# Two-block transformer on one core: products wait by bank instead of by stage

## What was changed

Waits on `took_a` and `took_v` are set by the banks that the next products write. `products` can leave out its wait at the start (`resumed`) and keeps the one inside, which looks two pairs back. The second token-major sets wait for the count from before the first set, and cross attention's two sets use banks 4 and 5, then 6 and 7, where they used 4 and 5, then 0 and 1. The second half of the feed-forward begins with banks 4 to 7 and waits for the last pairs of the first half only ahead of banks 0 and 2. Cross attention's scores start when the copies of queries and keys are out, and the wait for the values comes ahead of the first transposes. The products themselves are the same.

```diff
--- before.py
+++ after.py
@@ -515,10 +515,11 @@
                                       k == 0, k == KC - 1)
                 return last
 
-            def products(st, slab, ticket, step, pairs, split_base, act_h=xh, act_l=xl, w=T):
-
-                pe.wait_ge(took_a, ticket)
-                pe.wait_ge(took_v, ticket)
+            def products(st, slab, ticket, step, pairs, split_base, act_h=xh, act_l=xl, w=T, resumed=False):
+
+                if not resumed:
+                    pe.wait_ge(took_a, ticket)
+                    pe.wait_ge(took_v, ticket)
                 if split_base is not None:
                     pe.wait_ge(S["xl"], split_base + 1)
 
@@ -585,7 +586,7 @@
 
             def front(st):
                 token_major(st["slab"], st["took"], 4, xh, xl, TT, T, st["xl"] - KC)
-                token_major(st["slab"] + 4, st["took"] + 1, 0, xh, xl, TT, VG, None)
+                token_major(st["slab"] + 4, st["took"], 0, xh, xl, TT, VG, None)
                 chunk0 = st["slab"] + 8
 
                 def chunk(j, ks):
@@ -899,11 +900,13 @@
                 products(st, st["slab"], st["took"], st["prod"], NF, st["xl"] - KC)
 
             def ffn_out(st):
-                pe.wait_ge(took_a, st["took"])
-                pe.wait_ge(took_v, st["took"])
 
                 def one(slab, k_h, k_l, first):
-                    for o in range(KC):
+                    for o in (4, 5, 6, 7, 0, 1, 2, 3):
+                        if first and o < 4 and o % 2 == 0:
+
+                            pe.wait_ge(took_a, st["took"] - 1 + o // 2)
+                            pe.wait_ge(took_v, st["took"] - 1 + o // 2)
                         a, b = tile_of(slab, o)
                         last = passes(bank[o][:], a, b, k_h, k_l, first, False)
                     last.then_inc(prod, 1)
@@ -930,7 +933,7 @@
             def da_project(st):
                 products(st, st["slab"], st["took"], st["prod"], 8, st["xl"] - KC)
                 for half in range(2):
-                    token_major(st["slab"] + 16 + 4 * half, st["took"] + 8 + half, 4 - 4 * half, xh, xl, TT, T, None)
+                    token_major(st["slab"] + 16 + 4 * half, st["took"] + 8 * half, 4 - 4 * half, xh, xl, TT, T, None)
 
             def da_rope(st):
                 pe.wait_ge(took_a, st["took"])
@@ -972,13 +975,14 @@
             def xa_project(st):
                 products(st, st["slab"], st["took"], st["prod"], 4, st["xl"] - KC)
                 pe.wait_ge(S["msplit"], st["msplit"] + 2)
-                products(st, st["slab"] + 8, st["took"] + 4, st["prod"] + 4, 4, None, mh, ml, MEM)
+                products(st, st["slab"] + 8, st["took"] + 4, st["prod"] + 4, 4, None, mh, ml, MEM, resumed=True)
                 for half in range(2):
-                    token_major(st["slab"] + 16 + 4 * half, st["took"] + 8 + half, 4 * (1 - half), mh, ml, MT, T, None)
+                    token_major(st["slab"] + 16 + 4 * half, st["took"], 4 + 2 * half, mh, ml, MT, T, None)
 
             def xa(st):
-                pe.wait_ge(took_a, st["took"])
-                pe.wait_ge(took_v, st["took"])
+                tiles_left = 1 if st["layer"] else 2
+                pe.wait_ge(took_a, st["took"] - tiles_left)
+                pe.wait_ge(took_v, st["took"] - tiles_left)
 
                 def score_unit(hd):
                     for t in range(TT):
@@ -1002,6 +1006,9 @@
                 for hd in range(4):
                     if hd < 3:
                         score_unit(hd + 1)
+                    if hd == 0:
+                        pe.wait_ge(took_a, st["took"])
+                        pe.wait_ge(took_v, st["took"])
                     for tiles in ((0, 1), (2, 3)):
                         transposes(st, hd, lambda t, k: xpa[:, hd % 2, t, k * P:(k + 1) * P], lambda t: MT, tiles)
                         if hd and tiles[0] == 0:
@@ -1029,7 +1036,7 @@
 
             def xa_rest(st):
                 products(st, st["slab"], st["took"], st["prod"], 4, st["xl"] - KC)
-                token_major(st["slab"] + 8, st["took"] + 4, 4, mh, ml, MT, T, None)
+                token_major(st["slab"] + 8, st["took"], 4, mh, ml, MT, T, None)
 
             pe.wait_ge(consts_made, 3)
             does = dict(rms=rms, ln=rms, front=front, nsa=nsa, w_out=w_out, pg=pg, ffn_in=ffn_in, ffn_out=ffn_out,
@@ -1474,7 +1481,7 @@
                 copy_pairs(st, st["slab"], st["took"], st["prod"], 4, xq)
                 copy_pairs(st, st["slab"] + 8, st["took"] + 4, st["prod"] + 4, 4, xk, MEM)
                 for half in range(2):
-                    copy_tiles(st["slab"] + 16 + 4 * half, st["prod"] + 8 + 4 * half, 4 * (1 - half), MT,
+                    copy_tiles(st["slab"] + 16 + 4 * half, st["prod"] + 8 + 4 * half, 4 + 2 * half, MT,
                                xv[:, :, 512 * half:512 * half + 512], T)
 
             def xa(st):
@@ -1998,7 +2005,7 @@
                 copy_pairs(st["prod"], 4, xq)
                 copy_pairs(st["prod"] + 4, 4, xk, MEM)
                 for half in range(2):
-                    copy_tiles(st["prod"] + 8 + 4 * half, 4 * (1 - half), MT, xv[:, :, 512 * half:512 * half + 512], T)
+                    copy_tiles(st["prod"] + 8 + 4 * half, 4 + 2 * half, MT, xv[:, :, 512 * half:512 * half + 512], T)
 
             def xa_rest(st):
                 copy_pairs(st["prod"], 4, xq)
```

## The program it belongs to

```python
def swiglu_ffn(x, w_in, w_out):
    h = x @ w_in                          # 1024 -> 2 x 2816
    g, u = jnp.split(h, 2, axis=-1)
    return (jax.nn.silu(g) * u) @ w_out   # 2816 -> 1024
...
    for i in range(DEPTH):                # DEPTH = 2
        x = layer_norm(a * x + 0.5 * swiglu_ffn(x, ffn_w_in[i, 0], ffn_w_out[i, 0]), ...)
        h = diff_attention(...) if i == 0 else pool_mixer(...)
        x = layer_norm(a * x + h, ...)
        x = layer_norm(a * x + memory_cross_attention(x, mem, xa_wq[i], xa_wkv[i], xa_wo[i]), ...)
        x = layer_norm(a * x + 0.5 * swiglu_ffn(x, ffn_w_in[i, 1], ffn_w_out[i, 1]), ...)
```

## Where the time went without the edit

| | before |
|---|---|
| timed, median of 3 (lowest to highest) | 3454.52 us (3448.89 to 3455.54) |
| the profiled execution's own time | 3436.58 us |
| its span | 3434.8 us |
| mean granted TensorE clock | 0.955 |
| granted clock in the four feed-forward stages of the second block (1082 to 1450, 2044 to 2395, 2421 to 2770, 3051 to 3405 us) | 0.99, 1.00, 1.00, 1.00 |
| TensorE matmul busy | 3133.0 us (91%) |
| GpSimd, one low part of a slab (L366) | 2501 ns, 464 times |
| ScalarE, one high part of a slab (L1061) | 1046 ns, 464 times |
| ScalarE, table load ahead of cross attention's exponentials (at 1937.76 us) | 1.28 us |
| ScalarE, copy of one bank of the values of the memory (at 1937.17 us) | 0.58 us |
| TensorE, products of one slab of the memory's values (casts of L1061 at 1933.39 and 1936.21 us wait for them) | 2.8 us |
| TensorE, one matmul of 256 columns in the feed-forward (L497, L499, L501) | 279 ns |

### One profiled run, no edit

The page is one execution under the profiler, slowest core; times in us unless marked ns, Lnnn a source line. Parts: engine busy times, 40 slices in busy tenths (PEclk is TensorE's granted clock), DMA queues, the critical chain, the costliest instruction groups (busy, mean ns, idle before and its releaser), DMA issues.

```text
span 3434.8 us, 58832 instructions
## 1 busy us (share of the span) xinstructions
PE 3133.0 (91%) x24246; PEld 2855.9 (83%) x24246; DVE 1201.1 (35%) x2047; ACT 1107.8 (32%) x1823; POOL 1381.2 (40%) x667
## 2 busy tenths in 40 slices
PE   5999898999888999998788889999999977899997
PEld 5987487987578999987358789999899966789997
DVE  2434742444743111122853251111312075341103
ACT  3223633222633222231443342222322133342222
POOL 4433144443133444355104444443544443244442
PEclk9999899999899999999889999999999998999999
DMA  4212012212011222222002212222222231122221
GB/s 165 78 41 71 7 62 93 81 44 74 13 50 66 95 98 99 79 91 79 1 13 98 99 62 98 96 100 80 87 97 94 102 117 49 56 79 98 98 96 51
DMA packets 72086, 262.16 MB, mean 76 GB/s; under 512 B 7920, under 2 KB 8560, under 8 KB 70800
## 3 DMA queue, kind: packets, MB, share of 16 engines
q1 hardware_dynamic: 70048, 250.32, 21.6%
q10 hardware_dynamic: 1904, 9.94, 0.8%
HBM read 258.13 MB, written 2.10 MB: 76 GB/s over the span
## 4 chain that ended last, share of the span: by engine, by line
PE 83%; DVE 11%; ACT 3%; issue 2%; POOL 0%; DMA 0%; SPq 0%; DVEq 0%; ACTq 0%; POOLq 0%
PE bank L497 24%; PE bank L499 23%; PE bank L501 23%; PE bank L620 1%; PE bank L807 1%; PE bank L839 1%; PE bank L823 1%; DVE s L1560 1%; PE bank L997 1%; ACT wh L1061 1%; PE bank L583 1%; DVE small L1793 1%; PE bank L671 1%; PE bank L988 1%; PE bank L877 1%
## 5 line engine op out<-in xcount | busy, mean ns | idle before, releaser
L366 POOL TENSOR_TENSOR wl<-raw,wh 128x1024 fp32r<-128x1024 f32 x464 | 1154.2, 2501 | 1911.6 <-ACT wh L1061 1911.6
L497 PE MATMUL bank<-xh,wh 128*128 128x256 f32 x5120 | 1034.5, 284 | 78.6 <-POOL xl L380 57.3
L499 PE MATMUL bank<-xl,wh 128*128 128x256 f32 x5120 | 1017.6, 281 | 0.0
L501 PE MATMUL bank<-xh,wl 128*128 128x256 f32 x5120 | 1015.8, 280 | 0.0
L497 PEld LDWEIGHTS bank<-xh,wh 128*128 128x128 f32 x5120 | 791.8, 192 | 104.9 <-issue 102.7
L1061 ACT CAST wh<-raw 128x1024 fp32r<-128x1024 f32 x464 | 471.0, 1046 | 1132.6 <-PE bank L501 1086.9
L499 PEld LDWEIGHTS bank<-xl,wh 128*128 128x128 f32 x5120 | 790.6, 192 | 0.0
L501 PEld LDWEIGHTS bank<-xh,wl 128*128 128x128 f32 x5120 | 788.0, 191 | 0.0
L497 PE MATMUL bank<-hh,wh 128*128 (+1 forms) x1408 | 277.9, 279 | 5.8 <-ACT sg L1391 5.8
L501 PE MATMUL bank<-hh,wl 128*128 (+1 forms) x1408 | 277.7, 279 | 0.0
L499 PE MATMUL bank<-hl,wh 128*128 (+1 forms) x1408 | 277.6, 279 | 0.0
(11 more groups left out here) (324 smaller groups left out, 3454.7 us busy)
## 6 DMA issues: line engine op xcount, KB each, us to landing
raw<-in_slabs SPq DMA_DIRECT2D x464, 512.0 KB, 3.2
h<-in_x_t SPq DMA_DIRECT2D x1, 2048.0 KB, 8.5
w1v<-in_w ACTq DMA_DIRECT2D x2, 1024.0 KB, 4.8
side<-in_pp_w ACTq DMA_DIRECT2D x2, 1024.0 KB, 4.9
xm<-in_mem_t ACTq DMA_DIRECT2D x2, 1024.0 KB, 4.7
out<-h SPq DMA_DIRECT2D x8, 256.0 KB, 2.0
side<-in_w SPq DMA_DIRECT2D x1, 1024.0 KB, 14.5
vt<-in_p_t ACTq DMA_DIRECT2D x2, 512.0 KB, 5.9
```

Of the source, the lines that this page charges most:

```text
L366: nc.gpsimd.tensor_tensor(wl[:, n % RING, :], raw[:, n % RING, :], wh[:, n % RING, :], A.subtract).then_inc(w_low, 1)
L497: nc.tensor.matmul(dst[:, c], high_l, high_r[:, c], start=first and n == 0, stop=False)
L499: nc.tensor.matmul(dst[:, c], high_l, low_r[:, c], start=False, stop=False)
L501: out = nc.tensor.matmul(dst[:, c], low_l, high_r[:, c], start=False, stop=last and n == len(parts) - 1)
```

## Timing with the edit

The edit saved 1.2% of the run time.

The changed kernel took 3403.98 us (median of 4, 3393.23 to 3418.81), the kernel before 3451.7 us in the same comparison (median of 4, 3444.82 to 3455.54). The ratio is 0.9875, with a 95% interval of 0.985 to 0.990: 47.7 us by the medians, 35 to 52 us by the interval. The prediction was 3429 us, between 3419 and 3440. The direction was right, the size was not.

What follows compares the result with a forecast made beforehand. The prediction took TensorE, busy for 91% of the span, to bound the kernel. Listed waits of 28.0 us less 1.0 and 1.2 us gave about 25.8 us of gain, so 3429 us, between 3419 and 3440.

Steps and rivals of the forecast that it cites:

- all 28.0 us are on the chain: Seams of feed-forward, front stages, differential attention's projection and cross attention: TensorE's listed waits, 28.0 us, all delay the kernel.
- 2.2 us of idle time that would come back: Two discounts: 1.0 us for weights of the memory products, 1.2 us before cross attention's first exponentials.
- The first exponential of cross attention: Scores start 1.6 us earlier, but bank copy and 1.28 us table load precede the exponential: 0.6 us lost, twice.
- Waits for weights: Memory products: slabs come every 2.5 us behind a 1.0 us cast, against 2.8 us of TensorE; 1 us back.
- the feed-forward loses nothing: Feed-forward seams: four of eight banks are free, each holding TensorE about 1.7 us, longer than the longest wait; no loss.
- The other side: Feed-forward stages: without pauses, clock falls 1% (14 us) and weight waits appear, ending about 3465 us; chance of slower 0.02.

Runs made afterwards that it cites:

- the second (43.7 us): The changed kernel timed again without any edit, against the kernel before on one chip: 3393.25 us (median of 6), ratio 0.989 (0.9856 to 0.9923).

## Looking back

### Why the prediction was right in direction and too small

Main cause: TensorE bounds these stages, and 14 of its pauses between runs of products went. They were listed at 28.0 us in the trace, but cost 38 us; the forecast counted the listed time alone, less 2.2 us. The 38 us are the difference with one chance part taken out. In every execution the matmuls of 256 columns start either 113.3 ns apart (narrow) or 117.8 ns (wide), at an equal granted clock, and two executions of one kernel differ in how many are wide. Taking 4.5 ns for each wide one off the span leaves 3408.8 and 3407.8 us in two traces of the kernel before and 3371.7 and 3368.1 us in two of the changed kernel. The next table shows the same by stretches, between the starts of the same matmuls and without the wide spacings. Listed are the waits that the change removes. The columns are single traces in us: the old waits in two of the kernel before and one of the changed kernel with the waits of that stretch put back, the new waits in the other traces of the changed kernel and its variants.

```
stretch                                  listed    old waits              new waits                        saved
token-major sets, layer 0, front        4.5 in   39.6 39.3 39.2         35.6 35.4 35.6 36.8 35.8            3.5
token-major sets, layer 1, front         both    38.9 40.0 40.0         36.5 36.1 35.7 36.8 36.1            3.4
differential attention's projection        4.8   142.6 142.7 143.4      135.0 135.9 135.9 135.8 136.1       7.2
cross attention, layer 0                   8.7   128.3 131.0 129.2      117.9 118.0 117.7 116.9 116.8      12.0
cross attention, layer 1                   4.2   89.2 87.4 89.1         83.6 82.9 82.9 81.9 82.1            5.9
four feed-forward stages                   5.8   1502.1 1504.1 1504.2   1498.0 1497.6 1497.4 1498.6         5.6
sum                                       28.0                                                             37.6
```

With parts of the old waits put back into the changed kernel, the time without wide spacings rose in each case: by 5.6 us with the feed-forward's four waits, by 11.9 us with cross attention's six, and by 14.0 us with the other four, those of the token-major sets in the front stages and the differential attention. Together that is 31.5 us, 6 us less than the table, as the stretches outside of cross attention were about 6 us quicker in the one trace with its waits put back.

1. **The pauses lie on the path and their waits go.** The prediction said that all 28.0 us are on the chain, as nothing else holds TensorE there. Right: none of these waits is in the trace after, and at these seams only 0.7 us of waits for weights are new.

2. **The step that failed: a pause was priced at its listed wait.** The forecast took 25.8 us, the listed 28.0 us less 2.2 us of idle time that would come back. Two costs of a pause are not in the listed time. With 38.4 us in place of 25.8 the forecast would have been about 3416 us, already below its own range.
   - Half clock behind it. The trace before granted 1.2 GHz instead of 2.4 GHz for 6.8 us, from 1882.8 us, at the end of the pause of 3.1 us between query and memory products. There (columns: stretch, length, busy us of PE, PEld, DVE, ACT, POOL, granted clock, DMA share, GB/s):

```profile
1840.00:1880.00 40.00, 40.00 (x356) 40.00 (x355) 5.67 (x6) 11.92 (x14) 18.19 (x9) 1.00 0.24 79
1880.00:1890.00 10.00, 6.92 (x36) 6.75 (x35) 0.69 (x1) 2.47 (x3) 4.67 (x2) 0.66 0.32 105
```

   and the same seam in the changed kernel, where the run goes on:

```profile
1828.00:1868.00 40.00, 40.00 (x353) 40.00 (x352) 5.48 (x6) 11.74 (x14) 18.05 (x9) 0.99 0.23 79
1868.00:1878.00 10.00, 9.21 (x80) 9.04 (x80) 1.11 (x2) 4.75 (x6) 6.84 (x3) 1.00 0.29 104
```

   A granted clock of 0.66 in the one and 1.00 in the other. Behind that pause the matmuls of the kernel before started 0.21 us apart (1883.79 and 1884.00 us):

```profile
1883.44 0.55 PE L497 MATMUL bank<-mh,wh 128*128 128x256 f32 x1 [3.08 <-ACT xq L1142]
1883.79 0.42 PE L499 MATMUL bank<-ml,wh 128*128 128x256 f32 x1
1884.00 0.41 PE L501 MATMUL bank<-mh,wl 128*128 128x256 f32 x1
```

   The Trainium skill, "TensorE: Matmul & The Clock Gate", section "Back-to-back issue gap", gives N/1.2 ns for an isolated gap between matmuls of N columns at the lower clock, an estimate of 213 ns for 256; the trace agrees, with 0.21 us. Only some pauses were followed by half clock: those of 1.3 to 1.5 us in the feed-forward never, those of 2.2 to 3.1 us four times of seven in the first trace of the kernel before. With cross attention's waits put back half clock was back behind three of them. The clock that was not granted, (1 - mean clock) x span, was 155 and 152 us in two executions of the kernel before and 140 and 136 us in two of the changed one. The difference is about 15 us, an upper bound on average, since TensorE had no work in part of that time. What the stretches leave for half clock, beside the starts below, is about 6 us. A count at the matmuls gives somewhat more: in the stretches outside the feed-forward, those that started 150 to 235 ns behind the one before took 9 to 10 us more with the old waits than with the new, of which about 1 us belongs to the starts. So the size of this part is known to some 3 us.
   - The start itself. With 64 pauses put into the feed-forward, each cost 1.52 us for 1.26 us listed, so about 0.25 us more. At the feed-forward's own pauses it is the same: each took 1.69 us more, start to start, than the same place without the pause, for 1.45 us listed. For 14 pauses that is 3.5 us, an estimate from these two figures. The feed-forward stages as a whole saved 5.6 us, less than the 6.8 us by this, which their variation from trace to trace (1502 to 1504 and 1497 to 1499 us) can hide.

3. **The first exponential of cross attention.** The prediction took 1.2 us off, 0.6 us for each of two layers, since ScalarE's copy of a bank and table load stay ahead of the exponential. They do, but in layer 0, where it was looked up, nothing was lost. In the kernel before (VectorE's copy, ScalarE's table load and first exponential, VectorE's reciprocal behind the last):

```profile
1936.21 0.69 DVE L1635 COPY xv<-bank 128x512 f32<-128x512 f32 x1 [12.51 <-PE bank L501]
...
1937.76 1.28 ACT L1481 ACT_TABLE_LOAD   x1
...
1939.61 0.47 ACT L1307 ACTIVATE xpa<-bank,small 128x256 f32<-128x256 f32 x1 [0.57 <-DVE small L1794]
...
1942.80 0.20 DVE L2016 RECIPROCAL small<-small 128x8 f32<-128x8 f32 x1 [0.63 <-ACT xpa L1307]
```

   and in the changed kernel:

```profile
1915.06 0.69 DVE L1642 COPY xv<-bank 128x512 f32<-128x512 f32 x1 [10.19 <-PE bank L501]
...
1916.61 1.28 ACT L1488 ACT_TABLE_LOAD   x1
...
1917.91 0.47 ACT L1314 ACTIVATE xpa<-bank,small 128x256 f32<-128x256 f32 x1
...
1919.87 0.20 DVE L2023 RECIPROCAL small<-small 128x8 f32<-128x8 f32 x1 [0.75 <-ACT xpa L1314]
```

   From VectorE's copy to the reciprocal it was 6.59 us and is 4.81 us, 1.78 us less for a wait of 1.6 us. ScalarE's first exponential moved up by 0.55 us only, even less than forecast, but the maxima were ready by then and the four exponentials ran 0.45 us apart instead of 0.87 us. The discount looked at the first and not at the last.

4. **Waits for weights.** The prediction gave 1 us back for the weight slabs of the memory products, whose low parts GpSimd makes. TensorE's waits for such low parts rose from 1.3 to 2.0 us; in the second trace of the changed kernel they were 1.7 us. Right in kind and about in size.
   The prediction also said that the feed-forward loses nothing, as each of four free banks holds TensorE for 1.7 us, six matmuls of 279 ns. The conclusion holds, the reading does not: 279 ns is how long one matmul is busy, overlapping the next, and they start 113 ns apart. Six take 0.7 us and the four free banks 2.7 us, still longer than the wait of 1.5 us.

5. **The other side.** The prediction feared that TensorE, without pauses, would be granted less clock and wait for weights at each seam, at 3465 us. The mean granted clock of two traces each was 0.955 and 0.956 before and is 0.959 and 0.960, and the feed-forward kept 0.99 to 1.00. That theory is false here. Its price did not follow either: 25.8 us of gain less the 14 us of lost clock that it named would have ended at about 3443 us, and the other 22 us were not worked out.

6. **The range.** The matmuls of 256 columns start 113.3 or 117.8 ns apart at a granted clock of 1.00, and one spacing can hold for a whole feed-forward stage of 370 us. In traces of two executions of the changed kernel the wide one cost 45 and 19 us; its timed runs lay between 3388 and 3420 us, those of the kernel before between 3424 and 3462 us. A range of 21 us was narrower than what one kernel does from execution to execution, so even a right sum could have missed it by chance. The trace of the kernel before showed the two spacings (a mean of 279 ns busy per matmul hides them, the number of matmuls in 100 us doesn't), and the prediction did not look.

7. **What the medians have above 38 us** is 9 us in the first comparison (47.7 us) and 5 us in the second (43.7 us). Both intervals (35 to 52 us, and 26 to 49 us) hold 38 us, so this may be chance. A part may be the change's own, which is not shown: at the feed-forward's old pause the spacing turned from narrow to wide 5 times of 11, and never once the pause was gone, worth 8.7 us on average by this small sample. The changed kernel with only that pause put back was 13.4 us slower by the medians and 5.6 us without the wide spacings, which fits but lies within the spread of its runs. The number of wide spacings over the whole kernel does not settle it: 5784 and 9786 before, 10074 and 4116 after.

### What to carry to other kernels

A pause of the engine that bounds costs more than the idle time in its row: here 38 us for 28 us listed, as half clock followed some of the pauses of 2.2 us and more, and a start cost about 0.25 us beyond its row at the pauses where it was measured. Waits that cover a whole stage are worth splitting by the bank that the next product writes, and beginning with the banks that were freed first does it without added work. Before two traces are compared, count the matmuls per 100 us in stretches without a pause, at the same granted clock: if they differ, as 884 and 850 do here, the spans of two single executions say little, and differences have to be taken stretch by stretch or over many runs.

### What the runs showed of the hardware that was not expected

TensorE has two spacings for the same stream of weight loads and matmuls of 256 columns, 113.3 and 117.8 ns, at a granted clock of 1.00. It takes one at a start after a pause, even after one of 0.2 us (at 1492.3 us in the first trace of the kernel before), and can keep it for more than 3,100 matmuls. Once it turned narrow inside a run, at a start only 140 ns behind the one before (at 1873 us with cross attention's waits put back); the same program takes either at the same place. The Trainium skill, "TensorE: Matmul & The Clock Gate", section "Back-to-back issue gap", gives N/2.4 + 2.5 ns for an isolated gap at the higher clock, an estimate of 109 ns for 256 columns, and says that in a stream of weight loads and matmuls both set the spacing. The measured 113.3 and 117.8 ns are both above the first figure, and the measurement decides. What selects one of the two was not found: 5 of 11 starts from narrow went wide after a wait of 1.46 us on the copies out, but 6 of 55 after a wait of about 1.3 us on a cast.

The half clock also fell differently at one and the same pause: behind the 2.2 us between the token-major sets of the front stage it followed in layer 0 (3.4 us at 66.9 us) and not in layer 1 of the first trace of the kernel before, and in the second trace it was the other way round (3.4 us at 587.5 us, in layer 1).
